# Per-layer projection split around the last down pair, in a three-network transformer kernel on one Trainium2 core

## The chip, the cores and the metric

The kernel runs on one core of a Trainium2 chip. A core has a matrix engine (TensorE, "PE" in the profile, with "PEld" for its weight loads), VectorE (DVE), ScalarE (ACT), GpSimd (POOL) and a queue, SyncE (SP), which here only issues DMAs. Each engine runs its own instruction list in order and waits on semaphores. SBUF is the working memory; PSUM holds matmul results in eight banks of 128 x 512 fp32. The metric is the device time of one execution in microseconds (us); lower is better.

## What the reference computes

A sequence of 256 rows and width 1024 goes through a first block (two SwiGLU networks around an attention mixer) and a second block. Only the end of the second block matters here:

```python
x = x + conv_glu(rmsnorm_2(x, norm_ffn_g), w_ffn_gate, w_ffn_up, ffn_conv_w, ffn_conv_b, w_ffn_down)
gate = sigmoid(rmsnorm_2(x, norm_ple_g) @ w_ple_gate)     # 1024 -> 1024
x = x + (p @ w_ple) * gate                                # p: 256 x 256, w_ple: 256 x 1024
return rmsnorm_2(x, final_norm_g)
```

`conv_glu` is the third network: gate and up products with 2816 hidden columns, a convolution of three taps along the sequence, gelu, a product, and the down product. `p @ w_ple` is the per-layer projection. It depends on neither `x` nor the third network.

## The kernel before, in words

**Precision.** All operands are fp32. Each is split into a rounded high part and a remainder (`whi`, `wlo`; `xhi`, `xlo`; `hhi`, `hlo`), and a product is three matmuls: high by high, high by low, low by high (`three`). So a pair of 128-deep operands with 512 result columns costs three matmuls.

**Weights.** They stream in units of 128 x 1024 through a ring of six slots (`RING`), in one order numbered from 0; `U_FFN3`, `U_PLE` and `U_GATE` are the first units of the third network, the projection and its gate. SP loads a unit when the one that was six places earlier has its remainder (`room`); ACT writes the high part (`split`, after the DMA has landed and after PE has used the unit six places earlier, counted by `w_used`); DVE writes the remainder (`split`, after ACT's). PE waits for `lo_done`. The order of each engine's list is written out by hand, and so a wait holds everything behind it on that engine.

**The third network** (`ffn_conv`) goes through the hidden columns in 11 steps of 256. In a step PE does gate and up (four units, result transposed, banks 0 and 1), then the down product of the step before (two units, accumulating in banks 2 to 5: bank `2 + 2 m + n` holds row tile m, column half n). The elementwise work of a step runs meanwhile on DVE and ACT: `scaled_halves` (DVE line 1797), `conv_mid` (ACT 1311), `conv_taps` (DVE 1818), `conv_gelu` (ACT 1316), `conv_mul` (DVE 1825), the high part (ACT 1347 in the last step) and the remainder (DVE 1861). After the last gate and up product nothing but `down(10)` is left for PE to do until the last step's remainder is there. Then comes `down_last`: four chunks of six matmuls, chunk c being one of the banks 2 to 5.

**Between the network and the gate.** After chunk c DVE adds it to x (`update`, line 1873). PE transposes the sum (`norm_chunk`, line 681, four 128 x 128 transposes) into bank 6 or 7, DVE scales it by the gain (`scaled`, line 1726), ACT makes the high part (`norm_hi`, line 1218), and POOL the remainder (`lo`, line 2535). PE's transposes of chunk c - 1 stand behind its matmuls of chunk c. The fourth chunk's come after those of p.

**The end of the program** on PE before: transposes of p into bank 0 (line 1178); `norm_chunk(5, 3)`; a wait for p's remainder (`plo_done`, from DVE line 2488, which waits for ACT line 1660); two projection units into banks 2 to 5 (24 matmuls); four gate units of column half 0 for both row tiles (`kblock`, banks 0 and 1), four of column half 1 by row tiles (`tile_passes`, banks 6 and 7), 96 matmuls in all. ACT takes the sigmoid (line 1669); DVE multiplies by the projection (line 2500) and adds to x (line 2502); then the last norm and the store.

Of the kernel before, what the change touches and what calls it, by code (L numbers as in the profile page):

```python
# [21 lines left out]
F32 = mybir.dt.float32  # L22
# [3 lines left out]
ALU = mybir.AluOpType  # L26
# [39 lines left out]
U_PLE = U_FFN3 + 6 * STEPS  # L66
U_GATE = U_PLE + 2
UNITS = U_GATE + 8

# [40 lines left out]
def program(nc, t, out):  # L110
    ctx = ExitStack()
    with ctx:
# [107 lines left out]

        ROW = QT0

        T_AT = {1: (arena, ARENA, TA), 2: (arena, ARENA, TB), 4: (cv, 2 * S, 0), 8: (sg, 2 * HID, 0),
# [29 lines left out]
        def chunk_T(tensor, c):  # L253

            m, n = divmod(c, 2)
            return tensor[:, n * 4 * S:(n + 1) * 4 * S].rearrange("p (k s) -> p k s", k=4)[:, :, m * P:(m + 1) * P]

        def bank4(b):
# [75 lines left out]

        TILE0_FFN, TILE0_OUT, TILE0_ALL = (1, 3, 6), {U_OUT2: 5}, 7

# [21 lines left out]
        def _(sp):  # L358
            def room(u):

                sp.wait_ge(*lo_ready(u - RING + 1))
# [21 lines left out]

            def ffn(base, wg, wu, wd, first=False):
                for j in range(4):
                    if base + j >= RING:
                        room(base + j)
                    load_gu((base + j) % RING, wg, wu, j, slice(0, HID))

                if first:  # L390
                    step(base, wg, wu, wd, 1, first=True)
                with sp.Fori(2 if first else 1, STEPS) as i:
                    step(base, wg, wu, wd, i)
                for b in range(2):
                    u = base + 6 * STEPS - 2 + b
                    room(u)
                    load_down(u % RING, wd, slice((2 * STEPS - 2 + b) * P, (2 * STEPS - 1 + b) * P))

            def step(base, wg, wu, wd, i, first=False):
# [48 lines left out]
            for i, (n, j) in enumerate(OUT2_ORDER):  # L448
                room(U_OUT2 + i)
                load_cols((U_OUT2 + i) % RING, t["w_out_2"][0], 2 * j, n * 512, 512)  # L450
            ffn(U_FFN3, t["w_ffn_gate_2"][0], t["w_ffn_up_2"][0], t["w_ffn_down_2"][0])
            for k in range(2):
                room(U_PLE + k)
                load_down((U_PLE + k) % RING, t["w_ple_2"][0], slice(k * P, (k + 1) * P))
            for n in range(2):
# [9 lines left out]
        def _(pe):  # L465
# [87 lines left out]
            def down_last(f, base, nxt):  # L553

                u = base + 6 * STEPS - 2
                pe.wait_ge(*lo_ready(u + 2))
                pe.wait_ge(sem("hlo_half"), f + 1)
                for ch in range(4):
                    m, n = divmod(ch, 2)
                    for b in range(2):  # L560
                        if (ch, b) == (0, 1):
                            pe.wait_ge(sem("hlo_done"), STEPS * (f + 1))
                        o = ((u + b) % RING) * UNIT + n * 512
                        a = slice(b * S + m * P, b * S + (m + 1) * P)
                        mm = three(bank[2 + ch][:, :], hhi[:, a], hlo[:, a], whi[:, o:o + 512],
                                   wlo[:, o:o + 512], False, b == 1)
                    if ch < 3:
                        mm.then_inc(sem("acc_full"), 1)
                    else:
                        mm.then_inc(sem("w_used"), 2)  # L570
                    if ch >= 1:
                        norm_chunk(nxt, ch - 1)
# [54 lines left out]
            def row_turn():  # L627
# [5 lines left out]
                mm.then_inc(sem("row_full"), 1)  # L633

            def ffn_conv(base):
                n0 = STEPS * 2
# [26 lines left out]
                with pe.Fori(2, STEPS - 1) as i:  # L663
                    gate_up(i)
                    down(i)
                gate_up(STEPS - 1)
                down(STEPS - 1)
                down_last(2, base, 5)

            def norm_chunk(n, c):  # L670

                m, h = divmod(c, 2)
                if n == 0:
                    pe.wait_ge(sem(f"x_in{c}"), 16)
                else:

                    pe.wait_ge(sem("nx_ready"), NX_BASE[n] + c + 1)
                if 4 * n + c >= 2:
                    pe.wait_ge(sem("xg_done"), 4 * n + c - 1)
                for k in range(4):  # L680
                    mm = pe.transpose(bank[6 + c % 2][:, k * P:(k + 1) * P],  # L681
                                      x[:, m * D + h * 512 + k * P:m * D + h * 512 + (k + 1) * P], ident)
                mm.then_inc(sem("nt_full"), 1)
# [490 lines left out]

            pe.wait_ge(sem("p_in"), 16 * M)
            for k in range(2):
                for m in range(M):
                    mm = pe.transpose(bank[0][:, k * S + m * P:k * S + (m + 1) * P],
                                      av(PIN + m * 256 + k * P, [P]), ident)
            mm.then_inc(sem("pT_full"), 1)  # L1180
            norm_chunk(5, 3)

            pe.wait_ge(sem("nx_ready"), NX_BASE[5] + 4)
            pe.wait_ge(sem("plo_done"), 1)
            for k in range(2):
                pe.wait_ge(*lo_ready(U_PLE + k + 1))
                down_unit((U_PLE + k) % RING, k, k == 0, k == 1)
            pe.wait_ge(sem("xlo_done"), 24)
            kblock(U_GATE, (0, 1))
            tile_passes(U_GATE + 4, (6, 7))  # L1190


        @block.scalar
        def _(act):
# [102 lines left out]
            def ffn_conv(base):  # L1297
# [43 lines left out]
                step(STEPS - 1)  # L1341
                conv_mid(STEPS)
                conv_gelu(STEPS)
                for kt in range(2):
# [311 lines left out]
            split(U_OUT2 + 7 + RING)  # L1656
            ffn_conv(U_FFN3)
            norm_hi(5, (0, 1))
            act.wait_ge(sem("pT_full"), 1)
            act.activation(hhi[:, :], bank[0][:, :], ACT.Copy).then_inc(sem("phi_done"), 1)  # L1660
            norm_hi(5, (2, 3))
            for j in range(4):

                split(U_FFN3 + 6 * STEPS - 2 + j + RING)
            stats(6, x)
            for j in range(2):
                split(U_GATE + j + RING)
            def gate(n, m):
                act.activation(av(STG2 + 512 * (2 * n + m), [512]), bank[(0, 6)[n] + m][:, :], ACT.Sigmoid,
                               scale=sm(RSTD + m)).then_inc(sem("gate_done"), 1)  # L1670
# [6 lines left out]
            def last_root(m):  # L1677
                act.wait_ge(sem("ms_done"), 14 + 2 * m + 2)
                act.activation(sm(RST8 + m), sm(MS + m), ACT.Sqrt).then_inc(sem("rstd_done"), 1)

            act.wait_ge(sem("w_used"), U_GATE + 4)
            for m in range(M):
                gate(0, m)
            act.wait_ge(sem("ss_done"), 14)
            for m in range(M):
# [3 lines left out]
                last_squares(0, m)  # L1689
            act.wait_ge(sem("tile0_full"), TILE0_ALL)  # L1690
            gate(1, 0)
# [13 lines left out]
        def _(dve):  # L1705
# [16 lines left out]
            def scaled(n, gain, c):  # L1722

                dve.wait_ge(sem("nt_full"), 4 * n + c + 1)
                g = cols_a[:, gain + 4 * (c % 2):gain + 4 * (c % 2) + 4].unsqueeze(2).to_broadcast([P, 4, P])
                dve.tensor_tensor(chunk_T(xg, c), bank4(6 + c % 2), g, ALU.mult).then_inc(sem("xg_done"), 1)

# [61 lines left out]
            def ffn_conv(base):  # L1789
# [65 lines left out]
                conv_weights(STEPS)  # L1855
                conv_taps(STEPS)
                conv_mul(STEPS)
                for kt in range(2):
# [7 lines left out]
            def add_ffn(f, base, half=0.5):  # L1866

                def update(c):
                    if c < 3:
                        dve.wait_ge(sem("acc_full"), 3 * f + c + 1)  # L1870
                    else:
                        dve.wait_ge(sem("w_used"), base + 6 * STEPS)
                    dve.scalar_tensor_tensor(x_chunk(c), bank[2 + c][:, :], half, x_chunk(c), ALU.mult, ALU.add
                                             ).then_inc(sem("nx_ready"), 1)
                return update
# [602 lines left out]
            split(U_OUT2 + 7 + RING)  # L2478
            ffn_conv(U_FFN3)
            update = add_ffn(2, U_FFN3, 1.0)  # L2480
            update(0)
# [4 lines left out]
            update(3)  # L2486
            dve.wait_ge(sem("phi_done"), 1)
            dve.tensor_tensor(hlo[:, :], bank[0][:, :], hhi[:, :].bitcast(F32), ALU.subtract).then_inc(sem("plo_done"), 1)
            scaled(5, R_PLE, 2)
            scaled(5, R_PLE, 3)  # L2490
            for j in range(4):
                split(U_FFN3 + 6 * STEPS - 2 + j + RING)
            rstd(6)
            for j in range(2):
                split(U_GATE + j + RING)
            def gated(n, m):

                dve.wait_ge(sem("gate_done"), 2 * n + m + 1)
                g = av(STG2 + 512 * (2 * n + m), [512])
                dve.tensor_tensor(g, bank[2 + 2 * m + n][:, :], g, ALU.mult).then_inc(sem("ple_done"), 1)  # L2500
                dve.wait_ge(sem("ple_done"), 2 * n + m + 1)
# [157 lines left out]
```

## Time and profile before

| | |
|---|---|
| time, three runs | 950.34, 952.95, 953.09 us; median 952.95 |
| the profiled execution | 952.54 us |
| its span, first to last instruction | 950.7 us |
| PE busy | 913.2 us (96%) |
| DVE, ACT, POOL busy | 589.7, 493.8, 115.1 us |
| mean granted TensorE clock | 0.992 of full speed |

The span is read from the core's first to its last instruction; the 1.8 us around it are in the time and not in the span. Granted clock 1.00 is 2.4 GHz, 0.50 is 1.2 GHz. Matmuls are pipelined: one shows about 0.39 us from start to end, but the next starts about 0.23 us after it.

### The profile page before, as it was taken

What the parts mean: (1) busy time and instruction counts of PE and PEld (TensorE: products, weight loads), DVE (VectorE), ACT (ScalarE), POOL (GpSimd) and SP (SyncE); (2) the same over time, 40 slices, a digit from 0 to 9 for tenths busy, and PEclk for the clock granted to TensorE, in tenths of its full rate; (3) what the DMA queues carried; (4) which work ended last, traced back from release to release, by engine and by line L of the source; (5) the groups of instructions that cost most, each with busy time, mean ns of one, the idle gap of its engine ahead of it and who ended that gap; (6) DMA issues with size and microseconds to landing.
All of it is one profiled execution on the core that took longest, in us unless ns stands there. A gap on an engine that the chain in (4) does not pass through costs nothing.

```text
span 950.7 us, 14233 instructions
## 1 busy us (share of the span) xinstructions
PE 913.2 (96%) x4869; PEld 769.8 (81%) x4869; DVE 589.7 (62%) x879; ACT 493.8 (52%) x733; POOL 115.1 (12%) x107
## 2 busy tenths in 40 slices
PE   7999999999999999999999999998899999999996
PEld 5788888888787777888888877886688999999875
DVE  5655555568756446655555558978556666767664
ACT  6444444465745546444444457555545544444463
POOL 5210000020033402000000021732002000000020
PEclk9999999999999999999999999999999999999998
DMA  9796666438622224756565637432235665555511
GB/s 317 209 265 200 213 199 208 151 116 261 221 79 78 89 66 129 226 178 198 181 194 183 189 94 243 144 122 90 89 114 172 192 201 190 179 190 171 194 45 45
DMA packets 122041, 157.43 MB, mean 166 GB/s; under 512 B 10048, under 2 KB 83012, under 8 KB 122001
## 3 DMA queue, kind: packets, MB, share of 16 engines
q1 hardware_dynamic: 119648, 151.65, 50.5%
q0 software_dynamic: 1904, 4.65, 2.0%
q10 hardware_dynamic: 448, 0.59, 0.2%
q8 instruction: 24, 0.39, 0.2%
q14 instruction: 17, 0.13, 0.0%
HBM read 155.79 MB, written 1.07 MB: 165 GB/s over the span
## 4 chain that ended last, share of the span: by engine, by line
PE 84%; DVE 9%; ACT 4%; issue 2%; DMA 1%; SPq 0%; DVEq 0%; ACTq 0%
PE bank L468 21%; PE bank L470 20%; PE bank L469 20%; PE bank L498 4%; PE bank L500 4%; PE bank L499 4%; DVE w_lo L1712 3%; ACT w_hi L1203 1%; PE bank L580 1%; PE bank L681 1%; PE bank L851 1%; PE bank L849 1%; PE bank L859 1%; ACT arena L1547 1%; DVE arena L2327 1%
## 5 line engine op out<-in xcount | busy, mean ns | idle before, releaser
L1719 DVE TENSOR_TENSOR w_lo<-w_raw,w_hi 128x1024 fp32r<-128x1024 f32 x180 | 220.3, 1225 | 177.3 <-ACT w_hi L1212 177.3
L1212 ACT ACTIVATE w_hi<-w_raw 128x1024 fp32r<-128x1024 f32 x180 | 190.2, 1058 | 210.3 <-PE bank L470 173.6
L468 PE MATMUL bank<-w_hi,x_hi 128*128 128x512 f32 (+1 forms) x680 | 273.7, 403 | 7.3 <-DVE w_lo L1712 2.6
L470 PE MATMUL bank<-w_hi,x_lo 128*128 128x512 f32 (+1 forms) x680 | 265.7, 391 | 0.0
L469 PE MATMUL bank<-w_lo,x_hi 128*128 128x512 f32 (+1 forms) x680 | 265.0, 390 | 0.0
L468 PEld LDWEIGHTS bank<-w_hi,x_hi 128*128 128x128 f32 x680 | 128.6, 189 | 40.7 <-issue 9.8
L1712 DVE TENSOR_TENSOR w_lo<-w_raw,w_hi 128x1024 fp32r<-128x1024 f32 x97 | 121.6, 1280 | 51.0 <-ACT w_hi L1203 50.7
L470 PEld LDWEIGHTS bank<-w_hi,x_lo 128*128 128x128 f32 x680 | 128.4, 189 | 27.3
L469 PEld LDWEIGHTS bank<-w_lo,x_hi 128*128 128x128 f32 x680 | 128.9, 189 | 23.6
L1203 ACT ACTIVATE w_hi<-w_raw 128x1024 fp32r<-128x1024 f32 x108 | 111.6, 1054 | 36.2 <-PE bank L470 33.8
L468 PE MATMUL bank<-w_hi,h_hi 128*128 128x512 f32 (+1 forms) x312 | 120.4, 386 | 5.7 <-DVE h_lo L1861 2.5
L469 PE MATMUL bank<-w_lo,h_hi 128*128 128x512 f32 (+1 forms) x312 | 118.6, 380 | 0.0
L470 PE MATMUL bank<-w_hi,h_lo 128*128 128x512 f32 (+1 forms) x312 | 118.6, 380 | 0.0
L2535 POOL TENSOR_TENSOR x_lo<-xg,x_hi 128x512 fp32r<-128x512 f32 x24 | 32.0, 1343 | 512.3 <-ACT x_hi L1218 512.2
L498 PE MATMUL bank<-x_hi,w_hi 128*128 128x256 f32 x320 | 90.8, 284 | 0.9 <-DVE hb L1848 0.9
L500 PE MATMUL bank<-x_hi,w_lo 128*128 128x256 f32 x320 | 90.7, 283 | 0.0
L499 PE MATMUL bank<-x_lo,w_hi 128*128 128x256 f32 x320 | 90.7, 283 | 0.0
L468 PEld LDWEIGHTS bank<-w_hi,h_hi 128*128 128x128 f32 (+1 forms) x312 | 56.4, 181 | 19.3 <-issue 5.0
L470 PEld LDWEIGHTS bank<-w_hi,h_lo 128*128 128x128 f32 (+1 forms) x312 | 56.3, 180 | 11.6
L469 PEld LDWEIGHTS bank<-w_lo,h_hi 128*128 128x128 f32 (+1 forms) x312 | 56.5, 181 | 10.3
L498 PEld LDWEIGHTS bank<-x_hi,w_hi 128*128 128x128 f32 x320 | 61.5, 192 | 1.7 <-issue 1.3
L499 PEld LDWEIGHTS bank<-x_lo,w_hi 128*128 128x128 f32 x320 | 61.5, 192 | 0.3
(301 smaller groups left out, 919.9 us busy)
## 6 DMA issues: line engine op xcount, KB each, us to landing
w_raw<-in_w_ffn_gate SPq DMA_DIRECT2D x132, 256.0 KB, 2.9
w_raw<-in_w_ffn_up SPq DMA_DIRECT2D x132, 256.0 KB, 3.1
w_raw<-in_w_ffn_down SPq DMA_DIRECT2D x132, 256.0 KB, 3.0
w_raw<-in_w_in SPq DMA_DIRECT2D x104, 256.0 KB, 3.1
w_raw<-in_w_out SPq DMA_DIRECT2D x32, 256.0 KB, 3.4
w_raw<-in_w_ple_gate SPq DMA_DIRECT2D x16, 256.0 KB, 3.4
arena<-bias_rows POOLq DMA_DIRECT2D x8, 256.0 KB, 4.7
w_raw<-in_cmp_w_k SPq DMA_DIRECT2D x8, 256.0 KB, 4.5
```

The costliest lines, as they stand in the source:

```text
L468: pe.matmul(out_, hi, wh, start=start, stop=False)
L469: pe.matmul(out_, hi, wl, start=False, stop=False)
L470: return pe.matmul(out_, lo, wh, start=False, stop=stop)
L498: pe.matmul(o, wh[:, kk, c], xh, start=(j, kk, blk % 2) == (0, 0, 0), stop=False)
L499: pe.matmul(o, wh[:, kk, c], xl, start=False, stop=False)
L500: mm = pe.matmul(o, wl[:, kk, c], xh, start=False, stop=(j, kk, blk % 2) == (3, 1, 1))
L580: mm = pe.transpose(bank[6 + g][:, kt * S + m * P:kt * S + (m + 1) * P], src, ident)
L1203: act.activation(whi[:, slot * UNIT:(slot + 1) * UNIT], raw[:, slot * UNIT:(slot + 1) * UNIT], ACT.Copy).then_inc(sem("hi_done"), 1)
L1212: act.activation(whi[:, slot * UNIT:(slot + 1) * UNIT], raw[:, slot * UNIT:(slot + 1) * UNIT], ACT.Copy).then_inc(sem("hi_done"), 1)
L1712: dve.tensor_tensor(wlo[:, s_], raw[:, s_], whi[:, s_].bitcast(F32), ALU.subtract).then_inc(sem("lo_done"), 1)
L1719: dve.tensor_tensor(wlo[:, s_], raw[:, s_], whi[:, s_].bitcast(F32), ALU.subtract).then_inc(sem("lo_done"), 1)
L2535: pool.tensor_tensor(chunk_T(xlo, c), chunk_T(xg, c), chunk_T(xhi, c).bitcast(F32), ALU.subtract).then_inc(sem("xlo_done"), 1)
```

## The change

The projection's two units move, with their loads. Unit 0 stands ahead of the last down pair, unit 1 behind it. In the diff's names, with `base` the first unit of the third network: `U_PLES = (base + 64, base + 67)`, `U_LAST3 = base + 65`. The transposes of p go ahead of the last `gate_up`, into bank 6; p's high part and remainder (ACT, DVE) are made among the last step's elementwise work and lie in chunk 3 of `xhi` and `xlo`, which that step no longer reads. The projection's results go to banks 0, 1, 6 and 7 in place of 2 to 5. The transposes of norm 5 use banks 2 to 5, each its own, without the wait for the bank's reader. The gate's first half also goes by row tiles (`tile_passes`), into banks 2 and 3, and its second half into banks 4 and 5. The splits of gate units 2 and 3 are moved forward on ACT and DVE.

```diff
+U_LAST3, U_PLES = U_PLE - 1, (U_PLE - 2, U_PLE + 1)
+        PLE_BANK = {(0, 0): 0, (1, 0): 1, (0, 1): 6, (1, 1): 7}
+        def norm_bank(n, c):
+            return 2 + c if n == 5 else 6 + c % 2
@@ SP: ffn
+                if ple is not None:
+                    room(U_PLES[0])
+                    load_down(U_PLES[0] % RING, ple, slice(0, P))
+                    last = U_LAST3
...
+                if ple is not None:
+                    room(U_PLES[1])
+                    load_down(U_PLES[1] % RING, ple, slice(P, 2 * P))
@@ PE
+            def ple_turn():
+                pe.wait_ge(sem("p_in"), 16 * M)
+                for k in range(2):
+                    for m in range(M):
+                        mm = pe.transpose(bank[6][:, k * S + m * P:k * S + (m + 1) * P],
+                                          av(PIN + m * 256 + k * P, [P]), ident)
+                mm.then_inc(sem("pT_full"), 1)
+            def ple_unit(k):
+                u = U_PLES[k]
+                pe.wait_ge(*lo_ready(u + 1))
+                o = (u % RING) * UNIT
+                for m in range(M):
+                    for n in range(2):
+                        c = slice(o + n * 512, o + (n + 1) * 512)
+                        mm = three(bank[PLE_BANK[m, n]][:, :], xT(xhi, 4 + 2 * k + m, 1), xT(xlo, 4 + 2 * k + m, 1),
+                                   whi[:, c], wlo[:, c], k == 0, k == 1)
+                    if (k, m) == (1, 0):
+                        norm_chunk(5, 3)
+                mm.then_inc(sem("w_used"), 1)
@@ PE: ffn_conv
+                ple_turn()
                 gate_up(STEPS - 1)
                 down(STEPS - 1)
+                pe.wait_ge(sem("h_done"), 2 * n0 + 2 * STEPS)
+                pe.wait_ge(sem("plo_done"), 1)
+                ple_unit(0)
                 down_last(2, base, 5)
+                ple_unit(1)
@@ PE: end
-            pe.wait_ge(sem("p_in"), 16 * M)
...
-            mm.then_inc(sem("pT_full"), 1)
-            norm_chunk(5, 3)
-            pe.wait_ge(sem("nx_ready"), NX_BASE[5] + 4)
-            pe.wait_ge(sem("plo_done"), 1)
-            for k in range(2):
-                pe.wait_ge(*lo_ready(U_PLE + k + 1))
-                down_unit((U_PLE + k) % RING, k, k == 0, k == 1)
-            pe.wait_ge(sem("xlo_done"), 24)
-            kblock(U_GATE, (0, 1))
-            tile_passes(U_GATE + 4, (6, 7))
+            tile_passes(U_GATE, (2, 3), ready=20)
+            tile_passes(U_GATE + 4, (4, 5))
@@ ACT: ffn_conv, last step
                 conv_mid(STEPS)
+                act.wait_ge(sem("pT_full"), 1)
+                act.activation(chunk_T(xhi, 3), bank4(6), ACT.Copy).then_inc(sem("phi_done"), 1)
                 conv_gelu(STEPS)
@@ ACT: end
+            split(U_GATE + 2)
             norm_hi(5, (0, 1))
-            act.wait_ge(sem("pT_full"), 1)
-            act.activation(hhi[:, :], bank[0][:, :], ACT.Copy).then_inc(sem("phi_done"), 1)
-            norm_hi(5, (2, 3))
-            for j in range(4):
-                split(U_FFN3 + 6 * STEPS - 2 + j + RING)
+            split(U_GATE + 3)
+            norm_hi(5, (2,))
+            act.wait_ge(sem("w_used"), U_GATE)
+            norm_hi(5, (3,))
+            for j in (4, 5):
+                split(U_GATE + j)
             stats(6, x)
@@ ACT: sigmoids
+            act.wait_ge(sem("tile0_full"), TILE0_GATE[0])
+            gate(0, 0)
             act.wait_ge(sem("w_used"), U_GATE + 4)
-            for m in range(M):
-                gate(0, m)
+            gate(0, 1)
@@ DVE: ffn_conv, last step
                 conv_taps(STEPS)
+                dve.wait_ge(sem("phi_done"), 1)
+                dve.tensor_tensor(chunk_T(xlo, 3), bank4(6), chunk_T(xhi, 3).bitcast(F32), ALU.subtract
+                                  ).then_inc(sem("plo_done"), 1)
                 conv_mul(STEPS)
@@ DVE: end
             ffn_conv(U_FFN3)
+            split(U_GATE + 2)
             update = add_ffn(2, U_FFN3, 1.0)
             update(0)
...
             update(3)
-            dve.wait_ge(sem("phi_done"), 1)
-            dve.tensor_tensor(hlo[:, :], bank[0][:, :], hhi[:, :].bitcast(F32), ALU.subtract).then_inc(sem("plo_done"), 1)
             scaled(5, R_PLE, 2)
+            split(U_GATE + 3)
             scaled(5, R_PLE, 3)
-            for j in range(4):
-                split(U_FFN3 + 6 * STEPS - 2 + j + RING)
+            for j in (4, 5):
+                split(U_GATE + j)
```

## Rows read from the trace of the kernel before

**Rows 1.** The page: busy time, share of the span and instructions of each engine.
```profile
PE 913.2 (96%) x4869; PEld 769.8 (81%) x4869; DVE 589.7 (62%) x879; ACT 493.8 (52%) x733; POOL 115.1 (12%) x107
```

**Rows 2.** Stretches: length, PE, PEld, DVE, ACT, POOL busy; granted clock, DMA.
```profile
880.00:885.00 5.00, 5.00 (x25) 4.13 (x24) 3.26 (x4) 1.74 (x2) 0.00 (x0) 1.00 0.74 252
...
902.00:904.00 2.00, 0.02 (x1) 0.00 (x0) 0.76 (x3) 1.09 (x3) 0.00 (x0) 1.00 0.17 65
904.00:904.50 0.50, 0.00 (x0) 0.00 (x0) 0.50 (x2) 0.50 (x2) 0.00 (x0) 0.58 0.00 0
904.50:907.00 2.50, 2.44 (x6) 1.99 (x7) 2.01 (x3) 1.66 (x2) 0.00 (x0) 0.50 0.00 0
```

**Rows 3.** PE in order of time: start, length, instruction, idle before it.
```profile
901.63 0.39 PE L470 MATMUL bank<-w_hi,h_lo 128*128 128x512 f32 x1
904.56 0.76 PE L468 MATMUL bank<-w_hi,h_hi 128*128 128x512 f32 x1 [2.54 <-DVE h_lo L1861]
...
914.90 0.47 PE L468 MATMUL bank<-w_hi,h_hi 128*128 128x512 f32 x1 [0.89 <-issue]
...
920.47 0.39 PE L468 MATMUL bank<-w_hi,x_hi 128*128 128x512 f32 x1
...
942.00 0.39 PE L470 MATMUL bank<-w_hi,x_lo 128*128 128x512 f32 x1
```

**Rows 4.** The chain that ended last: start, length, what.
```profile
904.43 0.14 issue
...
907.76 0.23 PE bank L469
...
913.00 0.44 PE bank L1178 x4
913.44 0.57 PE bank L681 x4
```

**Rows 5.** DVE in order of time.
```profile
900.39 1.67 DVE L1818 SCALAR_TENSOR_TENSOR cv<-hb,small,cv 128x255 f32<-128x255 f32 x4 [1.22 <-ACT cv L1311]
902.76 0.69 DVE L1825 TENSOR_TENSOR cv<-sg,hb 128x512 f32<-128x512 f32 x1 [0.69 <-ACT sg L1316]
903.99 0.76 DVE L1861 TENSOR_TENSOR h_lo<-cv,h_hi 128x256 fp32r<-128x256 f32 x2 [0.54 <-ACT h_hi L1347]
905.24 2.36 DVE L1719 TENSOR_TENSOR w_lo<-w_raw,w_hi 128x1024 fp32r<-128x1024 f32 x2 [0.49 <-ACT w_hi L1212]
907.52 0.69 DVE L1873 SCALAR_TENSOR_TENSOR x<-bank,x 128x512 f32<-128x512 f32 x1
...
914.11 0.69 DVE L2488 TENSOR_TENSOR h_lo<-bank,h_hi 128x512 fp32r<-128x512 f32 x1 [0.81 <-ACT h_hi L1660]
```

**Rows 6.** ACT in order of time.
```profile
899.26 1.09 ACT L1311 ACTIVATE cv<-hb,small 128x256 f32<-128x256 f32 x2 [1.54 <-DVE small L1806]
902.09 0.63 ACT L1316 ACTIVATE sg<-cv 128x512 f32<-128x512 f32 x1 [1.74 <-DVE cv L1818]
...
904.17 1.99 ACT L1212 ACTIVATE w_hi<-w_raw 128x1024 fp32r<-128x1024 f32 x2
...
913.48 0.60 ACT L1660 ACTIVATE h_hi<-bank 128x512 fp32r<-128x512 f32 x1 [0.75 <-PE bank L1178]
```

**Rows 7.** The gate units' loads: issues, and the time to landing.
```profile
890.36 0.80 SPq L369 DMA_DIRECT2D w_raw<-in_w_ple_gate  x2
...
DMA to landing us min/median/max: 2.7/3.4/4.6
```

**Rows 8.** An earlier stretch, columns as in rows 2.
```profile
652.00:654.00 2.00, 0.78 (x4) 0.32 (x2) 2.00 (x3) 2.00 (x3) 0.84 (x1) 1.00 0.01 4
654.00:656.00 2.00, 1.13 (x8) 0.97 (x8) 2.00 (x3) 0.03 (x1) 2.00 (x3) 1.00 0.76 253
```

**Rows 9.** POOL's last remainders, and the line of DVE's late ones.
```profile
916.14 2.54 POOL L2535 TENSOR_TENSOR x_lo<-xg,x_hi 128x512 fp32r<-128x512 f32 x2 [2.06 <-ACT x_hi L1218]
...
L1712 DVE TENSOR_TENSOR w_lo<-w_raw,w_hi x6: 1212/1216/2123, 917.6 to 927.9; 128x1024 fp32r<-128x1024 f32 x6
```

More of the change, by code:

```diff
@@ L333, in x_rows @@
             return t["x"][0, m * P:(m + 1) * P, n * 512:(n + 1) * 512]
-        TILE0_FFN, TILE0_OUT, TILE0_ALL = (1, 3, 6), {U_OUT2: 5}, 7
+        TILE0_FFN, TILE0_OUT, TILE0_GATE = (1, 3, 6), {U_OUT2: 5}, (7, 8)
         PL0, PL1 = U_QA[1] + RING, U_OUT1 + 6
@@ L382, in load_down, with ffn @@
                                  ).then_inc(sem(f"landed{slot}"), 16)
-            def ffn(base, wg, wu, wd, first=False):
+            def ffn(base, wg, wu, wd, first=False, ple=None):
                 for j in range(4):
@@ L393, in ffn @@
                     step(base, wg, wu, wd, i)
+                last = base + 6 * STEPS - 2
+                if ple is not None:
+                    room(U_PLES[0])
+                    load_down(U_PLES[0] % RING, ple, slice(0, P))
+                    last = U_LAST3
                 for b in range(2):
-                    u = base + 6 * STEPS - 2 + b
+                    u = last + b
                     room(u)
                     load_down(u % RING, wd, slice((2 * STEPS - 2 + b) * P, (2 * STEPS - 1 + b) * P))
+                if ple is not None:
+                    room(U_PLES[1])
+                    load_down(U_PLES[1] % RING, ple, slice(P, 2 * P))
             def step(base, wg, wu, wd, i, first=False):
@@ L450, in _ @@
                 load_cols((U_OUT2 + i) % RING, t["w_out_2"][0], 2 * j, n * 512, 512)
-            ffn(U_FFN3, t["w_ffn_gate_2"][0], t["w_ffn_up_2"][0], t["w_ffn_down_2"][0])
-            for k in range(2):
-                room(U_PLE + k)
-                load_down((U_PLE + k) % RING, t["w_ple_2"][0], slice(k * P, (k + 1) * P))
+            ffn(U_FFN3, t["w_ffn_gate_2"][0], t["w_ffn_up_2"][0], t["w_ffn_down_2"][0], ple=t["w_ple_2"][0])
             for n in range(2):
@@ L553, in down_last @@
             def down_last(f, base, nxt):
-                u = base + 6 * STEPS - 2
+                u = U_LAST3 if f == 2 else base + 6 * STEPS - 2
                 pe.wait_ge(*lo_ready(u + 2))
@@ L677, in norm_chunk @@
                     pe.wait_ge(sem("nx_ready"), NX_BASE[n] + c + 1)
-                if 4 * n + c >= 2:
+                if 4 * n + c >= 2 and n < 5:
                     pe.wait_ge(sem("xg_done"), 4 * n + c - 1)
                 for k in range(4):
-                    mm = pe.transpose(bank[6 + c % 2][:, k * P:(k + 1) * P],
+                    mm = pe.transpose(bank[norm_bank(n, c)][:, k * P:(k + 1) * P],
                                       x[:, m * D + h * 512 + k * P:m * D + h * 512 + (k + 1) * P], ident)
@@ L1173, in _ @@
             ffn_conv(U_FFN3)
-            pe.wait_ge(sem("p_in"), 16 * M)
-            for k in range(2):
-                for m in range(M):
-                    mm = pe.transpose(bank[0][:, k * S + m * P:k * S + (m + 1) * P],
-                                      av(PIN + m * 256 + k * P, [P]), ident)
-            mm.then_inc(sem("pT_full"), 1)
-            norm_chunk(5, 3)
-            pe.wait_ge(sem("nx_ready"), NX_BASE[5] + 4)
-            pe.wait_ge(sem("plo_done"), 1)
-            for k in range(2):
-                pe.wait_ge(*lo_ready(U_PLE + k + 1))
-                down_unit((U_PLE + k) % RING, k, k == 0, k == 1)
-            pe.wait_ge(sem("xlo_done"), 24)
-            kblock(U_GATE, (0, 1))
-            tile_passes(U_GATE + 4, (6, 7))
+            tile_passes(U_GATE, (2, 3), ready=20)
+            tile_passes(U_GATE + 4, (4, 5))
         @block.scalar
@@ L1668, in gate @@
             def gate(n, m):
-                act.activation(av(STG2 + 512 * (2 * n + m), [512]), bank[(0, 6)[n] + m][:, :], ACT.Sigmoid,
+                act.activation(av(STG2 + 512 * (2 * n + m), [512]), bank[2 + 2 * n + m][:, :], ACT.Sigmoid,
                                scale=sm(RSTD + m)).then_inc(sem("gate_done"), 1)
@@ L1679, in last_root @@
                 act.activation(sm(RST8 + m), sm(MS + m), ACT.Sqrt).then_inc(sem("rstd_done"), 1)
+            act.wait_ge(sem("tile0_full"), TILE0_GATE[0])
+            gate(0, 0)
             act.wait_ge(sem("w_used"), U_GATE + 4)
-            for m in range(M):
-                gate(0, m)
+            gate(0, 1)
             act.wait_ge(sem("ss_done"), 14)
@@ L1689, in _ @@
                 last_squares(0, m)
-            act.wait_ge(sem("tile0_full"), TILE0_ALL)
+            act.wait_ge(sem("tile0_full"), TILE0_GATE[1])
             gate(1, 0)
@@ L1725, in scaled @@
                 g = cols_a[:, gain + 4 * (c % 2):gain + 4 * (c % 2) + 4].unsqueeze(2).to_broadcast([P, 4, P])
-                dve.tensor_tensor(chunk_T(xg, c), bank4(6 + c % 2), g, ALU.mult).then_inc(sem("xg_done"), 1)
+                dve.tensor_tensor(chunk_T(xg, c), bank4(norm_bank(n, c)), g, ALU.mult).then_inc(sem("xg_done"), 1)
             def norm_x(n, gain, update):
@@ L1871, in update @@
                     else:
-                        dve.wait_ge(sem("w_used"), base + 6 * STEPS)
+                        dve.wait_ge(sem("w_used"), U_LAST3 + 2 if f == 2 else base + 6 * STEPS)
                     dve.scalar_tensor_tensor(x_chunk(c), bank[2 + c][:, :], half, x_chunk(c), ALU.mult, ALU.add
@@ L2499, in gated @@
                 g = av(STG2 + 512 * (2 * n + m), [512])
-                dve.tensor_tensor(g, bank[2 + 2 * m + n][:, :], g, ALU.mult).then_inc(sem("ple_done"), 1)
+                dve.tensor_tensor(g, bank[PLE_BANK[m, n]][:, :], g, ALU.mult).then_inc(sem("ple_done"), 1)
                 dve.wait_ge(sem("ple_done"), 2 * n + m + 1)
```

## The prediction

> **What bounds the kernel now.** I read the page first: PE is busy 913.2 of 950.7 us [rows 1], so a change gains only what it takes out of PE's pauses or slow stretches, or off the tail behind PE. Next came PE in order of time, for the pauses near the change. There are two. After `down(10)` PE is idle from 902.02 (901.63 + 0.39) to 904.56, released by the last step's remainder on DVE; after the transposes of p and of chunk 3 it is idle for 0.89 until 914.90 [rows 3]. From 914.90 to the last matmul it has no pause. Then came the stretches, for the clock: it was granted in full up to the first pause, fell 2.1 us into it (the 0.58 of the half microsecond from 904.00 puts the fall near 904.1), and stood at 0.50, the 1.2 GHz level, while the first matmuls of `down_last` ran [rows 2]. Last came DVE and ACT, for what PE waited for. In the last step each of them waits for the other in turn: taps on DVE, gelu on ACT, product on DVE, high part on ACT, remainder on DVE, ending at 904.75 [rows 5, 6]. That chain starts from PE's last gate and up product, so the pause follows from it.
>
> **What PE loses now.** A matmul starts 0.2266 us after the one before: (942.00 - 920.47) / 95 over the 96 of the gate [rows 3]. Losses from 902.02 on:
> - the first pause, 2.54;
> - the slow clock: the first seven matmuls of `down_last` take 907.76 - 904.56 = 3.20 [rows 3, 4], against 7 x 0.2266 = 1.59, so 1.61;
> - transposes of chunk 3, 0.57 against the 0.44 of the group before [rows 4], 0.13;
> - the wait for p's remainder, 0.89 [rows 3]: DVE's 0.69 at 914.11, behind ACT's 0.60 at 913.48 [rows 5, 6];
> - the first matmul after it, 0.47 [rows 3] against 0.23, 0.24.
>
> Sum 5.41. PE's work is 144 matmuls and five groups of transposes, before and after: 32.63 + 2.20 = 34.83 of the 40.37 from 902.02 to 942.39; 0.13 has no name.
>
> **Part by part, after.** Times below are on the clock of before.
>
> Transposes of p. They move ahead of the last `gate_up`, where PE has no pause in the stretches on both sides of 885 (5.00 busy of 5.00, [rows 2]). So 0.44 is paid there and 0.44 saved later: nothing in sum. Bounds: 0.44 gained if that place had slack, 0.13 lost as the group at 913.44 shows.
>
> p's high part and remainder. ACT's copy (0.60, [rows 6]) comes after `conv_mid`, from 900.35, and has until 902.09: it is hidden in 1.74 of idle. DVE's subtraction (0.69, [rows 5]) comes after the taps, 902.06 to 902.75, in a gap before the product that lasts from 902.06 to 902.76. The cover is exact to 0.01; if it fails, all of the 0.69 lies on the chain to `down_last`. I take nothing, as successive DVE instructions overlap slightly: the two splits end at 907.60 and the next starts at 907.52 [rows 5].
>
> First pause. DVE to PE costs 0.14 [rows 4], so projection unit 0 starts at 902.75 + 0.14 = 902.89: a pause of 0.87 in place of 2.54. Its weights (unit 64) come first in the list of splits of the step before (`split_step(base, i, 0)`), ahead of that step's elementwise work, so they are there. I take the clock to stay at 2.4 GHz: in the stretch 652 to 656 PE was idle for 1.22 + 0.87 of 4 us and the clock stayed at 1.00 [rows 8], and before it fell only 2.1 us into this pause. So the 1.61 goes, and 0.24 for the first matmul is kept.
>
> A new wait. PE runs unit 0 and chunks 0 and 1: 24 x 0.2266 + 0.24 = 5.68, to 908.57. `norm_chunk(5, 0)` then needs `update(0)`. On DVE three splits now stand before it: gate units 0 and 1, 2.36 as before from 905.24, and unit 2, 1.13 more (2.36 is 1.23 + 1.13), to 908.73. ACT has that unit's high part by 906.16 + 0.95 = 907.11 [rows 6], since PE frees the slot at 905.8 (902.89 + 0.24 + 2.72). Its load was issued at 890.36 and lands at most 4.6 later [rows 7]. So `update(0)` is 908.65 to 909.34, PE goes on at 909.48, and pauses 0.91 there, plus 0.13 for the group of transposes after it. Behind it on PE are chunk 2 and everything later; before, `update(0)` was done at 908.21 and PE did not wait. Bounds: nothing if `update(0)` came by 908.4; 1.8 if unit 0 ran at half clock.
>
> The rest of PE. After 909.48: transposes 0.57, chunks 2 and 3 2.72, three groups 1.32, unit 1 2.72. The gate starts at 916.81. It needs the high parts and remainders of chunks 0 and 1 (done by 914.8: `update(1)` 909.95, scaling to 912.8, ACT 0.62, POOL 1.3) and gate unit 3 (DVE about 915.9, first needed at 920.9). Chunk 3's high part waits for unit 1's end, 916.8; POOL ends near 918.8 and PE wants it at 925.0. Gate units 6 and 7 follow PE's first use of slots in row tile 1, at 923.6 and 925.0, are split by 927.2 and wanted at 930.4. The least cover is 3.2. The loads keep their number and order of issue. The wait of 0.89 is gone with its 0.24 and 0.13.
>
> Sum after: 0.87 + 0.24 + 0.91 + 0.13 = 2.15. Gain 5.41 - 2.15 = 3.26. The tail behind PE (942.39 to 950.7) keeps its order: the last sigmoid, two multiply-adds, the last norm, the store; nothing there is earlier or later against PE's end.
>
> **The shared port.** In the trace one of DVE's six late remainders took 2.12 against 1.22; the first of the six started at 917.6, while POOL's remainders ran until 918.68 [rows 9]. The Trainium skill, page "SBUF — State Buffer", section "Who interferes with whom", says that a VectorE instruction with two SBUF inputs and a GpSimd instruction that reads SBUF exclude each other, the later one standing still for the whole of the other. By that rule the moved splits are a danger to the change, and this trace agrees, with the 0.9 us of that row. After the change unit 2's split runs before POOL has anything, but unit 3's meets POOL's chunk 1 or 2 and unit 4's chunk 3. Each meeting costs DVE up to 0.9 (2.12 - 1.22) or POOL up to 1.3 (half of 2.54), against covers of 3.2 and more; so it adds nothing to the sum, and is the rival D below.
>
> **Against the runs.** The sum is made on the profiled execution: 952.54 - 3.26 = 949.3. The median of the runs is 0.4 higher. I forecast 949.4. A difference of 0.3%, 2.86 us, is about what a measurement of this kernel can tell from no change.
>
> **The rivals.**
> - A: the clock falls near 904.1 all the same. For: PE is idle there as before, and the new pauses, 0.87 and 0.91, lie 5.7 us apart. Against: [rows 8]. Price: low for 3.4 us (904.1 to 907.5), 8 matmuls at 0.42 (six in 2.5 us, [rows 2]). Unit 0 would end at 907.1 and not at 905.8, gate unit 2 would be split at 909.5, PE would go on at 910.25. 0.8 is lost: 950.1. Chance 0.12.
> - B: no second pause, because DVE reaches `update(0)` in time. For: POOL is idle then. Against: the three splits need 3.5 us from 905.24 by their row. Gain 3.26 + 0.91 + 0.13 = 4.3: 948.2. Chance 0.06.
> - C: p's subtraction does not fit its gap, 0.69 on the chain: 950.0; with ACT's 0.60 on it too, 950.6. For: the cover is 0.01. Against: the overlap above. Chance 0.12.
> - D: the change does not do what it says, as the gate waits in its row-tile passes for what the pause before had given time to prepare: four meetings at the port, or ACT's queue behind the wait for unit 1. It decides from a delay of 3.2, and takes the whole gain at 6.5: 952.5. Chance 0.04.
> - E, slower: the clock stays low through the projection and the down pair. Each matmul at 0.42 costs 0.2 more; with 31 of the 48 slow, 6.2 us, the kernel is 0.3% slower: 955.5. Against: before, the level came back after seven. Chance 0.04.
>
> **How the numbers follow.** The forecast has 0.62. Its own range is 948.5 to 950.4: the bounds of the transposes (0.44 and 0.13), of the second pause by half a microsecond, and the 0.4 between profile and median. The range for 8 in 10 reaches to B at 948.2 less 0.5, and to C's 950.6 and A's 950.1 with 1 us for the spread of the runs shown: 947.7 to 951.6; D, E and some of the forecast's own tails are left out. Faster by over 0.3%: 0.50 of the forecast's 0.62, whose gain is only 0.4 above the limit, and B's 0.06: 0.56. Slower: E, and a little of D: 0.05. Within 0.3%: the rest, 0.39.
>
> **What would show it.** In the profile after: the pause after `down(10)` 0.8 to 0.9, ended by DVE's subtraction for p, with the granted clock 1.00 throughout; a pause of about 0.9 before the first transposes of norm 5, ended by `update` on DVE, with three splits ahead of it; no pause after the last chunk; the gate's 96 matmuls without a gap; PE's end 3.3 earlier, near 939.1, and 8.3 behind it as before. It is wrong if the clock falls, if the product (gelu's partner) starts later than 0.7 after the taps, if the gate waits, or if the tail grows.

## The result, and the profile after

The changed kernel is faster: 947.91 us median of five runs (947.70 to 949.49) against 952.50 (five runs, 950.34 to 953.09); the ratio is 0.9961, 95% interval 0.9948 to 0.9974. The forecast was 949.4, range 947.7 to 951.6, so the time lies in the range, at its low end. In a second comparison, eleven runs of the same kernel had a median of 949.01 against 952.08 in 31 runs of the one before: ratio 0.9965, interval 0.9952 to 0.9978. The profiled execution took 949.49 with a span of 947.7, against 952.54 and 950.7.

As executions of one program differ by some us elsewhere (below), I read the change on one stretch, from the start of the last matmul of `down(9)` to the start of PE's last matmul. It is 942.00 - 884.65 = 57.35 us in the profile before and 938.95 - 884.85 = 54.10 after: 3.25 less, against the 3.26 of the sum. Around the stretch little changes: it starts 0.20 later than before, and from PE's end (939.34) to the end of the span there are 8.36 us, against 8.31. Line numbers after are those of the changed kernel: 478 to 480 for the old 468 to 470, 719 for 681, 1888 for p's subtraction, 1906 for `update`.

PE after, in order of time (start, length, instruction, idle before it), to be set against [rows 3]:

```profile
885.08 0.60 PE L650 MATMUL bank<-con,arena 128*128 128x128 f32 x4
885.44 0.36 PE L508 MATMUL bank<-x_hi,w_hi 128*128 128x256 f32 x1
...
902.26 0.39 PE L480 MATMUL bank<-w_hi,h_lo 128*128 128x512 f32 x1
903.39 0.47 PE L478 MATMUL bank<-w_hi,x_hi 128*128 128x512 f32 x1 [0.74 <-issue]
...
908.73 0.39 PE L480 MATMUL bank<-w_hi,h_lo 128*128 128x512 f32 x1
910.03 0.66 PE L719 MATMUL bank<-con,x 128*128 128x128 f32 x4 [0.91 <-DVE x L1906]
...
911.67 0.39 PE L480 MATMUL bank<-w_hi,h_lo 128*128 128x512 f32 x1
...
938.95 0.39 PE L480 MATMUL bank<-w_hi,x_lo 128*128 128x512 f32 x1
```

The reader is to see that 2.54 and 0.89 of idle have become 0.74 and 0.91, and that the second is ended by `update` on DVE. No other line between 885 and the end has idle time before it, so the gate's 96 matmuls run through. The stretches (columns as in [rows 2]) show the clock at 1.00 where it stood at 0.50:

```profile
902.00:904.00 2.00, 1.26 (x6) 0.74 (x6) 1.90 (x4) 0.63 (x1) 0.00 (x0) 1.00 0.34 117
904.00:908.00 4.00, 4.00 (x19) 3.30 (x18) 2.96 (x5) 3.57 (x5) 0.00 (x0) 1.00 0.02 4
...
910.00:938.00 28.00, 27.97 (x131) 23.26 (x132) 15.67 (x23) 16.64 (x25) 5.60 (x4) 1.00 0.06 20
```

DVE after, beside [rows 5]: p's subtraction in its gap, and three splits before the first `update`.

```profile
901.02 1.67 DVE L1848 SCALAR_TENSOR_TENSOR cv<-hb,small,cv 128x255 f32<-128x255 f32 x4 [1.23 <-ACT cv L1335]
902.61 0.68 DVE L1888 TENSOR_TENSOR x_lo<-bank,x_hi 128x512 fp32r<-128x512 f32 x1
903.39 0.69 DVE L1855 TENSOR_TENSOR cv<-sg,hb 128x512 f32<-128x512 f32 x1
904.62 0.76 DVE L1894 TENSOR_TENSOR h_lo<-cv,h_hi 128x256 fp32r<-128x256 f32 x2 [0.55 <-ACT h_hi L1374]
905.88 2.36 DVE L1749 TENSOR_TENSOR w_lo<-w_raw,w_hi 128x1024 fp32r<-128x1024 f32 x2 [0.50 <-ACT w_hi L1236]
908.16 1.22 DVE L1742 TENSOR_TENSOR w_lo<-w_raw,w_hi 128x1024 fp32r<-128x1024 f32 x1
909.29 1.28 DVE L1906 SCALAR_TENSOR_TENSOR x<-bank,x 128x512 f32<-128x512 f32 x2
```

ACT after, beside [rows 6]: p's copy is over at 901.46, and gelu starts at 902.73 because the taps end at 902.69, as late after them as before.

```profile
900.89 0.57 ACT L1369 ACTIVATE x_hi<-bank 128x512 fp32r<-128x512 f32 x1
902.73 0.63 ACT L1340 ACTIVATE sg<-cv 128x512 f32<-128x512 f32 x1 [1.26 <-DVE cv L1848]
```

Gelu ends at 903.36 and the product starts at 903.39. The subtraction ended at 903.29: it was free, by 0.1 and not by 0.01.

### The profile page after: what moved, and what is told of

Same layout as the page of the kernel before. It is cut to its first block, busy times and chain, and to the rows that moved or that the text cites. A ratio compares the mean times of both kernels' runs of the same rounds, so it can differ in the third digit from the quotient of the medians.

```text
span 947.7 us, 14231 instructions
## 1 busy us (share of the span) xinstructions
PE 912.9 (96%) x4869; PEld 769.1 (81%) x4869; DVE 589.2 (62%) x879; ACT 493.8 (52%) x733; POOL 114.6 (12%) x107
## 4 chain that ended last, share of the span: by engine, by line
PE 86%; DVE 8%; ACT 4%; issue 1%; DMA 1%; SPq 0%; DVEq 0%; ACTq 0%
PE bank L478 22%; PE bank L480 21%; PE bank L479 21%; PE bank L508 4%; PE bank L510 4%; PE bank L509 4%; DVE w_lo L1742 2%; ACT w_hi L1227 1%; PE bank L590 1%; PE bank L719 1%; PE bank L889 1%; PE bank L887 1%; PE bank L1071 1%; PE bank L897 1%; DMA w_raw<-in_w_ffn_up 1%
## 5 line engine op out<-in xcount | busy, mean ns | idle before, releaser
L478 PE MATMUL bank<-w_hi,x_hi 128*128 128x512 f32 (+1 forms) x688 | 276.8, 402 | 6.8 <-DVE hb L1780 2.2
L479 PE MATMUL bank<-w_lo,x_hi 128*128 128x512 f32 (+1 forms) x688 | 267.8, 389 | 0.0
L1742 DVE TENSOR_TENSOR w_lo<-w_raw,w_hi 128x1024 fp32r<-128x1024 f32 x97 | 121.2, 1272 | 53.1 <-ACT w_hi L1227 52.5
L478 PE MATMUL bank<-w_hi,h_hi 128*128 128x512 f32 (+1 forms) x304 | 116.3, 383 | 2.3 <-DVE h_lo L2055 1.8
L479 PE MATMUL bank<-w_lo,h_hi 128*128 128x512 f32 (+1 forms) x304 | 114.9, 378 | 0.0
L480 PE MATMUL bank<-w_hi,h_lo 128*128 128x512 f32 (+1 forms) x304 | 114.8, 378 | 0.0
L478 PEld LDWEIGHTS bank<-w_hi,h_hi 128*128 128x128 f32 (+1 forms) x304 | 54.5, 179 | 14.8 <-DVE h_lo L2055 2.3
L480 PEld LDWEIGHTS bank<-w_hi,h_lo 128*128 128x128 f32 (+1 forms) x304 | 54.4, 179 | 11.2
L479 PEld LDWEIGHTS bank<-w_lo,h_hi 128*128 128x128 f32 (+1 forms) x304 | 54.5, 179 | 10.0
```

The lines of the kernel that those rows point to most:

```text
L478: pe.matmul(out_, hi, wh, start=start, stop=False)
L479: pe.matmul(out_, hi, wl, start=False, stop=False)
L480: return pe.matmul(out_, lo, wh, start=False, stop=stop)
L1742: dve.tensor_tensor(wlo[:, s_], raw[:, s_], whi[:, s_].bitcast(F32), ALU.subtract).then_inc(sem("lo_done"), 1)
```

## The experiments

**The theory** from the sum: from PE's last gate and up product one chain runs over the elementwise work of the last step, the splits of gate units and `update(0)` to the first transposes of norm 5, and it holds PE there; after that PE runs on its own work. The early projection unit fills the pause ahead of the down pair and keeps the clock up; p's early remainder removes the 0.89. **Rivals**: another wait stands right behind the second pause; the gain is mostly p's preparation and the row tiles; the slow clock has another cause than the pause.

**Split of gate unit 2 behind the updates** (on the changed kernel, DVE):

```diff
             ffn_conv(U_FFN3)
-            split(U_GATE + 2)
             update = add_ffn(2, U_FFN3, 1.0)
...
             scaled(5, R_PLE, 0)
+            split(U_GATE + 2)
             update(2)
```

> The changed kernel with one move on VectorE: the remainder of gate unit 2 goes behind update(0), update(1) and the first scaling of norm 5. Measured on the stretch from the start of the last matmul of down(9) to the start of PE's last matmul: 57.35 us before, 54.10 in the changed kernel. Theory (one chain through the elementwise work of the last step, three splits and update(0) holds PE at the first transposes of norm 5): that pause of 0.91 goes, with 0.13 behind it, and the stretch is 53.1. Rival (another wait stands right behind, as update(2) or gate unit 2 comes late): the pause moves and the stretch stays at 54.0 to 54.3.

Measured: stretch 937.43 - 884.47 = 52.96, only the first pause left. 948.25 us median of eleven, ratio 0.9954, interval 0.9940 to 0.9969.

```profile
905.49 2.36 DVE L1749 TENSOR_TENSOR w_lo<-w_raw,w_hi 128x1024 fp32r<-128x1024 f32 x2 [0.50 <-ACT w_hi L1236]
907.77 0.69 DVE L1906 SCALAR_TENSOR_TENSOR x<-bank,x 128x512 f32<-128x512 f32 x1
...
909.96 1.22 DVE L1742 TENSOR_TENSOR w_lo<-w_raw,w_hi 128x1024 fp32r<-128x1024 f32 x1
```

`update(0)` now follows two splits, and PE does not wait. The 1.14 that goes is the 0.91 and the 0.13 of the theory and 0.1 more. No other wait stood behind.

**Both units ahead of the down pair** (on the changed kernel):

```diff
-U_LAST3, U_PLES = U_PLE - 1, (U_PLE - 2, U_PLE + 1)
+U_LAST3, U_PLES = U_PLE, (U_PLE - 2, U_PLE - 1)
...
                 ple_unit(0)
+                ple_unit(1)
                 down_last(2, base, 5)
-                ple_unit(1)
...
-            tile_passes(U_GATE, (2, 3), ready=20)
+            tile_passes(U_GATE, (2, 3), ready=20, nrm=5)
```

(The loads follow that order; the transposes of chunk 3 leave `ple_unit`, and ACT's wait for unit 1 goes.)

> The changed kernel with both projection units ahead of the last down pair; the transposes of chunk 3 go behind the first gate unit. VectorE's order is that of the changed kernel. Theory: PE comes to the first transposes of norm 5 some 2.7 us later, when update(0) is long done, so the second pause goes; stretch 53.1, with the pause after down(10) still 0.74. Rival (the projection has to stand behind the down pair to cover chunk 3's way into the gate): a new pause of 1 us or more inside the first gate pass; stretch 54.1 or more.

Measured: stretch 937.56 - 884.61 = 52.95; the one pause left is 0.73 after `down(10)`. 948.19 us median of ten, ratio 0.9959, interval 0.9943 to 0.9974. So the second unit need not stand behind the down pair for chunk 3's sake, and more PE work ahead of the chain's end has the effect of a shorter chain.

**The changed kernel again**, unaltered.

> The changed kernel once more, unaltered, to see how its time and the slow stretches of TensorE's clock elsewhere differ from execution to execution. Theory: the stretch around the change is 54.1 in every profile, and what differs between executions (945.9 to 947.7 in span so far) is whether the clock falls at one of the earlier pauses. Rival: the difference lies in the changed stretch itself, which is then 1 us or more from 54.1 in another execution.

Measured: stretch 938.42 - 884.33 = 54.09, pauses 0.74 and 0.94. The rival falls. The two profiles of this kernel differ elsewhere: in the first the clock fell at pauses near 655 (the second line here, 0.66), in this one it did not, but fell between 270 and 275 (granted clock 0.66 there).

```profile
650.00:655.00 5.00, 2.64 (x15) 1.89 (x13) 5.00 (x6) 2.10 (x3) 3.14 (x3) 1.00 0.31 105
655.00:660.00 5.00, 4.62 (x22) 3.67 (x23) 4.83 (x9) 0.19 (x1) 0.72 (x1) 0.66 0.30 102
```

**PE kept busy in the pause** (on the kernel before; the nine matmuls' result is not used):

```diff
                 down(STEPS - 1)
+                pe.wait_ge(sem("h_done"), 2 * n0 + 2 * STEPS)
+                for _ in range(9):
+                    pe.matmul(bank[0][:, :], xhi[:, 0:P], xhi[:, 0:512], start=True, stop=True)
                 down_last(2, base, 5)
```

> The kernel before, with nine extra matmuls of 512 columns (result unused, overwritten later) right after down(10), so that PE is busy for about 2.0 of the 2.54 us of the pause and nothing else is altered. Theory (the clock falls because PE idles there): granted clock 1.00 throughout, the first seven matmuls of the last down pair take 1.6 and not 3.2; stretch 57.35 - 1.6 = 55.7. Rival (the fall has another cause, or comes at a fixed time): the clock falls all the same and the stretch stays at 57.3.

Measured: the clock stood at 1.00 and the matmuls of the down pair kept their 0.23, but the stretch is 940.24 - 883.38 = 56.86, only 0.5 less. 952.02 us median of twelve, ratio 0.9998, interval 0.9985 to 1.0011. Both the theory (55.7) and the rival (57.3, with a fall) missed. PE's lines show why:

```profile
900.59 2.20 PE L670 MATMUL bank<-x_hi 128*128 128x512 f32 x9
903.28 0.47 PE L468 MATMUL bank<-w_hi,h_hi 128*128 128x512 f32 x1 [0.50 <-DVE h_lo L1864]
...
906.98 0.66 PE L684 MATMUL bank<-con,x 128*128 128x128 f32 x4 [0.70 <-DVE x L1876]
```

With a full clock PE comes early to the first transposes of norm 5, and waits 0.70 for `update(0)`, which stands behind two splits on DVE in the kernel before too. That the nine matmuls kept the clock up is not shown by this one profile: without them the clock stood in one of three executions of the kernel before (below). So the rival on the cause of the slow clock stays open.

**Busy pause and another order on DVE** (on the last one):

```diff
                 split_step(base, STEPS - 1, 4)
-                split_step(base, STEPS - 1, 5)
...
             update(0)
+            split(U_GATE + 1)
             update(1)
```

> The kernel before with the nine extra matmuls of the busy-pause kernel (57.35 before, 56.86 with them, where a wait of 0.70 for update(0) had opened behind two splits on VectorE), and the second of those splits moved behind update(0). Theory (a full clock was worth 1.6, of which 1.1 was taken back by that wait, so the slow clock had hidden the wait before): the wait goes and the stretch is 56.86 - 0.70 - 0.2 = 56.0. Rival (the full clock was worth only 0.5 in itself): 56.8.

Measured: stretch 939.13 - 883.14 = 55.99, and the wait of 0.70 is gone (949.68 us, one run). Against the execution of before in which the clock fell, a full clock with the way free is worth 57.35 - 55.99 = 1.36; with the splits in the way, 0.49.

```profile
903.73 1.22 DVE L1722 TENSOR_TENSOR w_lo<-w_raw,w_hi 128x1024 fp32r<-128x1024 f32 x1 [0.49 <-ACT w_hi L1215]
904.87 0.68 DVE L1875 SCALAR_TENSOR_TENSOR x<-bank,x 128x512 f32<-128x512 f32 x1
905.47 1.21 DVE L1715 TENSOR_TENSOR w_lo<-w_raw,w_hi 128x1024 fp32r<-128x1024 f32 x1
```

**Both units behind the down pair** (on the changed kernel):

```diff
-U_LAST3, U_PLES = U_PLE - 1, (U_PLE - 2, U_PLE + 1)
+U_LAST3, U_PLES = U_PLE - 2, (U_PLE, U_PLE + 1)
...
-                ple_unit(0)
                 down_last(2, base, 5)
+                ple_unit(0)
                 ple_unit(1)
```

(Loads in that order; gate units 2 and 3 are split behind the updates, as they need the down pair's slots.)

> The changed kernel with both projection units behind the last down pair; p's transposes, high part and remainder stay early, the gate stays by row tiles, and the splits of gate units 2 and 3 go behind the updates, as they need slots that the down pair now holds. Theory (the early unit is worth the pause after down(10) and its slow clock, less what the chain through update(0) takes back; the early remainder of p is worth 0.89 + 0.24): the pause after down(10) is 2.5 again, the clock falls in it, the wait of 0.89 is gone, and the stretch is 57.35 - 1.1 = 56.2. Rival (most of the gain is p's preparation and the gate by row tiles): 54.1 to 54.6.

Measured: stretch 938.89 - 883.21 = 55.68; 950.92 us median of ten, ratio 0.9982, interval 0.9969 to 0.9995. The 0.89 is gone and the 2.54 is back, as expected, but the clock stood through that pause, and a wait of 0.70 for `update(0)` came in its place:

```profile
903.55 0.47 PE L475 MATMUL bank<-w_hi,h_hi 128*128 128x512 f32 x1 [2.54 <-DVE h_lo L1891]
...
907.25 0.66 PE L716 MATMUL bank<-con,x 128*128 128x128 f32 x4 [0.70 <-DVE x L1903]
```

So 56.2 of the theory missed, and so did the rival's 54.1 to 54.6. Against the execution of the kernel before in which the clock stood as well (56.91, below) this kernel is 1.23 shorter, which is what the change gives without the early unit, p's preparation above all. The early unit gives the other 1.58 of 56.91 - 54.10 = 2.81. But the two kernels also differ on DVE: in the changed kernel three splits stand ahead of `update(0)`, here two. Against the first experiment, which has two there as well, the early unit is worth 55.68 - 52.96 = 2.72: the third split hides a part of its worth.

This kernel once more, unaltered:

> The kernel with both units behind the last down pair once more, unaltered: its stretch was 55.68 with the clock up through the pause. Theory: 55.7 without a fall, or 56.1 with one, as the fall costs 1.6 and saves the wait of 0.70 for update(0) and what comes with it. Rival (something in this kernel keeps the clock up): 55.7 again.

Measured: 938.34 - 882.66 = 55.68 again, without a fall (948.88 us, one run). Two executions do not tell the theory from the rival for this kernel.

**The kernel before, twice more.**

> The kernel before, unaltered. In its first profile the clock fell in the pause after down(10), 57.35 us of stretch; in the kernel with both units behind the down pair it stood through the same 2.54 us. Theory (the fall is not fixed by the pause's length; it comes in some executions): either a fall and 57.3, or none and a wait of about 0.7 for update(0) in its place, 56.8. Rival (this kernel always falls there): 57.3 with a fall in this run and in the next.

> The kernel before once more, for the same question: 57.3 with a fall of the clock in the pause after down(10), or 56.8 without.

Measured: one of each. In the first (951.82 us) the clock stood through the pause of 2.54 and PE waited 0.74 for `update(0)`; the stretch is 941.26 - 884.35 = 56.91.

```profile
904.26 0.47 PE L468 MATMUL bank<-w_hi,h_hi 128*128 128x512 f32 x1 [2.54 <-DVE h_lo L1861]
...
907.96 0.66 PE L681 MATMUL bank<-con,x 128*128 128x128 f32 x4 [0.74 <-DVE x L1873]
...
914.16 0.47 PE L468 MATMUL bank<-w_hi,h_hi 128*128 128x512 f32 x1 [0.89 <-issue]
```

Its clock while the down pair starts (columns as in [rows 2]):

```profile
904.00:907.00 3.00, 2.74 (x12) 2.17 (x12) 2.51 (x4) 1.86 (x2) 0.00 (x0) 1.00 0.00 0
```

In the second (952.35 us) it fell, and PE did not wait for `update(0)`; the stretch is 941.81 - 884.35 = 57.46. Its clock:

```profile
901.00:904.00 3.00, 0.71 (x4) 0.25 (x2) 1.76 (x4) 1.40 (x4) 0.00 (x0) 1.00 0.23 82
904.00:907.00 3.00, 2.75 (x7) 2.20 (x8) 2.51 (x4) 1.85 (x2) 0.00 (x0) 0.50 0.00 0
907.00:909.00 2.00, 2.00 (x12) 1.64 (x10) 1.14 (x3) 0.00 (x0) 0.00 (x0) 0.89 0.75 250
```

So the same pause ends with a fall in two of three executions of one program, and the fall costs about half a microsecond here, not 1.61.

**p's parts one place earlier** (on the changed kernel):

```diff
@@ ACT, last step
+                act.wait_ge(sem("pT_full"), 1)
+                act.wait_ge(sem("w_used"), base + 6 * STEPS - 4)
+                act.activation(chunk_T(xhi, 3), bank4(6), ACT.Copy).then_inc(sem("phi_done"), 1)
                 conv_mid(STEPS)
-                act.wait_ge(sem("pT_full"), 1)
-                act.activation(chunk_T(xhi, 3), bank4(6), ACT.Copy).then_inc(sem("phi_done"), 1)
                 conv_gelu(STEPS)
...
@@ DVE, last step
                 conv_weights(STEPS)
-                conv_taps(STEPS)
                 dve.wait_ge(sem("phi_done"), 1)
                 dve.tensor_tensor(chunk_T(xlo, 3), bank4(6), chunk_T(xhi, 3).bitcast(F32), ALU.subtract
                                   ).then_inc(sem("plo_done"), 1)
+                conv_taps(STEPS)
```

> The changed kernel with p's high part ahead of conv_mid on ScalarE and its remainder ahead of the taps on VectorE, so that projection unit 0 can follow down(10) at once. Theory (from the last gate and up product to the first transposes of norm 5 the elementwise chain with three splits sets the time): the pause of 0.74 after down(10) goes and the second grows from 0.9 to about 1.9; stretch 54.1 as in the changed kernel. Rival (the pauses add up): stretch 53.1, the second pause still 0.9.

Measured: unit 0 follows `down(10)` at the usual 0.22 (900.35, 900.57), and the pause at the transposes is 1.84. The stretch is 937.03 - 882.93 = 54.10, as in the changed kernel to the hundredth (947.57 us, one run). The rival, pauses that add up (53.1), falls. The two pauses are one slack of the chain; where PE spends it does not matter.

```profile
900.35 0.39 PE L480 MATMUL bank<-w_hi,h_lo 128*128 128x512 f32 x1
900.57 0.39 PE L478 MATMUL bank<-w_hi,x_hi 128*128 128x512 f32 x1
```

**That edit and both units ahead, together.**

> Both projection units ahead of the down pair and p prepared early, the two edits together. Theory: PE has 5.4 us of projection to do while the chain runs to update(0), so both pauses go and the stretch is PE's own work, 52.95 - 0.74 - 0.24 = 52.0. Rival (the chain still holds PE somewhere, or chunk 3 opens a pause in the gate): 52.5 or more.

Measured: stretch 936.03 - 884.09 = 51.94. PE has no pause from `down(10)` to its end:

```profile
901.00:911.00 10.00, 10.00 (x47) 8.29 (x47) 7.47 (x12) 4.20 (x6) 0.00 (x0) 1.00 0.40 131
```

947.72 us median of twelve (945.05 to 951.44) against 951.73 in 23 runs, ratio 0.9962, interval 0.9947 to 0.9977. The stretch is 2.2 shorter than in the changed kernel, and the fastest of its runs lies 2.65 below the fastest of the changed kernel's sixteen (945.05 against 947.70). The intervals of the whole time overlap, though, so by the whole time it is not shown to be faster than the changed kernel.

## Why the prediction was right, and where it missed

**The stretch.** The sum gave 3.26 and the profile 3.25; three terms can be set side by side. First pause: 0.87 forecast, 0.74 measured, as DVE's subtraction started 0.08 before the taps' row ends and PE followed it after 0.10, not 0.14. Second pause: 0.91 forecast and measured, and the experiment with the later split removed it, which is rival B's case (gain 57.35 - 52.96 = 4.39, 4.3 forecast). Transposes of p: 0.44 forecast; after, 885.08 to 885.44 and a first product that lasts 0.36 where 0.28 is usual, so 0.44. That the sums agree to 0.01 is luck: the 0.13 that the first pause came out short is made up by small amounts that the sum did not have. The largest is 0.10 in the transposes behind the second pause: from 910.03 to the end of chunk 2 at 911.67 + 0.39 = 912.06 there are 2.03 us, 0.67 more than six matmuls at 0.2266, where 0.57 was forecast.

**The clock's term was mis-sized as a cause.** The prediction counted 1.61 as lost to the slow clock, or 1.37 without the 0.24 that it keeps for the first matmul, and the wait for `update(0)` as new, since "before, `update(0)` was done at 908.21 and PE did not wait". The 1.37 fits where the way is free, 1.36 with the other order on DVE. In the kernel before it was not free. The wait was there already: 0.70 with PE kept busy, 0.74 in an execution of the kernel before in which the clock did not fall. The slow matmuls had hidden it. The fall costs 57.35 - 56.91 = 0.44 to 57.46 - 56.91 = 0.55 in the kernel before. The sum came out all the same, as it set the losses of one whole execution, in which the slow matmuls stood where the wait would have been, against the waits of the changed kernel; wrong is the share given to each. Against the execution of before without a fall the change gains 56.91 - 54.10 = 2.81 on the stretch.

**The ground for the clock was weak.** [rows 8] showed pauses without a fall; in the changed kernel's own profile the clock fell at the same pauses, and the kernel before falls or does not at its 2.54. Rows of one execution do not show that the clock will stand. That it stood in the changed stretch is seen in both profiles of the changed kernel, so A and E did not come in them. Over all the profiles, where PE's pause behind `down(10)` was 0.74 or less, or none, the clock stood in eight of eight; where it was 2.54, in three of five. This fits a shorter pause that keeps the clock up, but so few executions do not show it.

**Cover.** C did not come: product and gelu kept their places. D did not come: gate unit 3's split took 1.38 beside POOL, where 1.22 is usual, and POOL's chunk 2 took 1.71 where 1.30 is usual; none of it reached PE. Each overlaps the other engine's row before it, the split by 0.29 with POOL's chunk 1 and POOL's chunk 2 by 0.56 with the split. The Trainium skill, page "SBUF — State Buffer", section "Who interferes with whom", says that a VectorE instruction with two SBUF inputs contends with a GpSimd instruction that reads SBUF. These rows agree with that, with 0.16 and 0.41 us lost.

```profile
915.14 1.38 DVE L1742 TENSOR_TENSOR w_lo<-w_raw,w_hi 128x1024 fp32r<-128x1024 f32 x1
...
914.13 1.30 POOL L2568 TENSOR_TENSOR x_lo<-xg,x_hi 128x512 fp32r<-128x512 f32 x1 [0.68 <-ACT x_hi L1242]
915.96 1.71 POOL L2568 TENSOR_TENSOR x_lo<-xg,x_hi 128x512 fp32r<-128x512 f32 x1 [0.53 <-ACT x_hi L1242]
```

**The whole time.** The median of the five runs is 1.5 below the forecast, the median of the eleven 0.4; the medians of the two kernels differ by 4.59 in the first comparison and by 3.07 in the second, where the stretch gives 3.25. Executions of one program differ with the mean granted clock: of the 31 runs of the kernel before, those at 0.995 took 950.0 to 950.9 and the one at 0.986 took 956.4. The profiles show falls elsewhere: one near 690 in every profile, and others near 270 and 655 that come and go. That the first five runs had fewer of these than usual fits, but only their mean clocks are known, so it stays argued.

## What to carry to other kernels

A slow stretch or a pause on the busiest engine is not worth its length: find which chain would hold that engine next if the loss were gone, and count only up to there. Where a chain through other engines ends in a wait, there are two ways to gain, a shorter chain (one split behind the update, 1.1 us) or more independent work ahead of its end (both units, 1.1 us); moving the pause from one place to another gives nothing while the chain stays as long. Read a clock's fall from more than one execution, and judge a change of a few us on its own stretch of the trace beside the whole time.

## What the runs showed of the hardware

The same idle time of 2.54 us on TensorE, in three executions of one program, ended with the granted clock at the 1.2 GHz level twice (stretches 57.35 and 57.46) and at 2.4 GHz once (56.91). In the changed kernel's profiles pauses of 1.62 and 1.12 us near 655 were followed by a fall in the first (0.66 of full clock from 655 to 660), and pauses of 1.64 and 1.13 by none in the second (1.00).
